# Prompt attention scores: the query's rest against rounded keys alone, as two 64-row products into two banks

### Which function is being tuned?

```python
def fox_attend(q, k, v, cq, ck, q_pos, k_pos):
    s = jnp.einsum("bqhd,bkhd->bhqk", q, k, preferred_element_type=jnp.float32) * (HEAD_DIM ** -0.5)
    bias = jnp.swapaxes(cq, 1, 2)[:, :, :, None] - jnp.swapaxes(ck, 1, 2)[:, :, None, :]
    mask = k_pos[None, :] <= q_pos[:, None]
    p = jax.nn.softmax(jnp.where(mask, s + bias, -jnp.inf), axis=-1)
    return jnp.einsum("bhqk,bkhd->bqhd", p.astype(v.dtype), v)

def sb_attend(q, k, v, q_pos, k_pos):
    z = jnp.einsum("bqhd,bkhd->bhqk", q, k, preferred_element_type=jnp.float32) * (HEAD_DIM ** -0.5)
    mask = k_pos[None, :] < q_pos[:, None]
    log_1m = jnp.where(mask, jax.nn.log_sigmoid(-z), 0.0)
    suffix = lax.cumsum(log_1m, axis=3, reverse=True) - log_1m
    a = jnp.where(mask, jnp.exp(jax.nn.log_sigmoid(z) + suffix), 0.0)
    return jnp.einsum("bhqk,bkhd->bqhd", a.astype(v.dtype), v)
```

### What was edited?

The second score product now multiplies the query's rest with the rounded keys alone, so the product of the two rests is left out. It needs 64 rows of TensorE. So that two such products, in different rows, can go one after the other into two banks, the keys of the second bank lie exchanged in `k_hl`: rounded part in partitions 64 to 127, rest in 0 to 63. In a forgetting head these are the last 512 keys, and its units with one bank (u >= 4) keep two products of 128 rows. In a stick-breaking head every other run of 64 keys is exchanged; each unit is halved over two banks, the mask of the diagonal is added in two halves, the sigmoids read runs of 64 columns from the two banks in turn, and in three heads the units u >= 4 stay in one bank (`one_bank`). VectorE's `prep` takes one operation on 64 partitions for a forgetting head and two for a stick-breaking one.

```diff
@@ -1089,8 +1089,32 @@
                         following = None
                     yield hh, u, ahead, g_ahead, following
 
-        def sc_view(u, n):
+        HALF = HD
+
+        def kind_of(p, g):
+
+            return int(p >= NPAIR) if isinstance(p, int) else g
+
+        def in_halves(ap):
+
+            return ap.rearrange("p (m b c) -> p m b c", b=2, c=HALF)
+
+        def half_major(ap):
+
+            return ap.rearrange("p (b m c) -> p m b c", b=2, c=HALF)
+
+        def one_bank(p, hh, u):
+
+            return u >= 4 and isinstance(p, int) and head_of(p, hh) in (NHEAD // 2, NHEAD // 2 + 1, NHEAD - 1)
+
+        def fox_view(u, n):
             return flat(bank[:, SC + 2 * (u % 2):SC + 2 * (u % 2) + 2, :])[:, 0:n]
+
+        def sb_view(p, hh, u, n):
+            at = SC + 2 * (u % 2)
+            if one_bank(p, hh, u):
+                return in_halves(bank[:, at, 0:n])
+            return bank[:, at:at + 2, 0:n // 2].rearrange("p b (m c) -> p m b c", c=HALF)
 
         def load_twice(sp, dst, src, col, hh, s):
             rows_of = src[0:SEQ, bass.ds(col + hh * HD, HD)].rearrange("(t p) d -> p t d", p=P)
@@ -1195,16 +1219,28 @@
                 else:
                     pe.wait_ge(dpt_moved_act, 2 * NU_D)
                     pe.wait_ge(dpt_moved_dve, 3 * NU_D)
-                for seg in range((n + 511) // 512):
-                    w = min(512, n - seg * 512)
-                    out = bank[:, SC + 2 * (u % 2) + seg, 0:w]
-                    diagonal = seg == i // 4 and g and u < 4
-                    for a in (q_hh, q_ll):
-                        mm = pe.matmul(out, a[:, hh, i * P:i * P + P], k_hl[:, hh, seg * 512:seg * 512 + w],
-                                       start=(a is q_hh), stop=(a is q_ll and not diagonal), skip_group_check=True)
-                    if diagonal:
-                        mm = pe.matmul(out[:, w - P:w], identb[:], mask[1][:], start=False, stop=True,
-                                       skip_group_check=True)
+                toks, at = slice(i * P, i * P + P), SC + 2 * (u % 2)
+                if u >= 4 and not g or one_bank(p, hh, u):
+                    out = bank[:, at, 0:n]
+                    keys = half_major(k_hl[:, hh, :])[:, 0:i + 1] if g else k_hl[:, hh, 0:n]
+                    pe.matmul(out, q_hh[:, hh, toks], keys, start=True, stop=False, skip_group_check=True)
+                    pe.matmul(out, q_ll[:, hh, toks], keys, start=False, stop=True, skip_group_check=True
+                              ).then_inc(sc_ready, 1)
+                    return
+                wide = (n // 2, n // 2) if g else (512, n - 512)
+                outs = [bank[:, at + b, 0:wide[b]] for b in range(2)]
+                diagonal = g and u < 4
+                for b in range(2):
+                    pe.matmul(outs[b], q_hh[:, hh, toks], k_hl[:, hh, b * 512:b * 512 + wide[b]], start=True, stop=False,
+                              skip_group_check=True)
+                for b in range(2):
+                    high = slice(b * HD, b * HD + HD)
+                    mm = pe.matmul(outs[b], q_ll[high, hh, toks], k_hl[high, hh, b * 512:b * 512 + wide[b]], start=False,
+                                   stop=not diagonal, skip_group_check=True)
+                if diagonal:
+                    for b in range(2):
+                        mm = pe.matmul(outs[b][:, n // 2 - HALF:n // 2], identb[:], mask[1][:, b * HALF:b * HALF + HALF],
+                                       start=False, stop=True, skip_group_check=True)
                 mm.then_inc(sc_ready, 1)
 
             def transpose_p(p, hh, u, g):
@@ -1369,14 +1405,15 @@
                 eng.wait_ge(pv_done, NU * (head_of(p, hh) - 1) + holder(lr + NTR - 8) + 1)
             return turned_p(hh, lr)[:, 0:w], bank[:, turn_at(u, lr, g), 0:w]
 
-        def split_k(act, p, hh, m):
+        def split_k(act, p, hh, m, g):
             h = head_of(p, hh)
             act.wait_ge(prep_tp, 2 * h + m + 1)
             if m == 0 and later(h, 2):
                 act.wait_ge(sc_ready, NU * (h - 1))
             elif m == 0 and h == 0:
                 act.wait_ge(dpv_done, NU_D)
-            act.activation(k_hl[:, hh, 512 * m:512 * m + 512], bank[:, prep_bank(h, m), :], ACT.Copy).then_inc(prep_hi, 1)
+            keys = half_major(k_hl[:, hh, :])[:, 4 * m:4 * m + 4] if g else in_halves(k_hl[:, hh, 512 * m:512 * m + 512])
+            act.activation(keys, in_halves(bank[:, prep_bank(h, m), :]), ACT.Copy).then_inc(prep_hi, 1)
 
         def act_prompt(act):
             def softmax(p, hh, u):
@@ -1392,8 +1429,9 @@
                 k, n = unit_of(p, hh, u), (TP - u) * P
                 wait_unit_free(act, p, hh, u)
                 act.wait_ge(sc_ready, k + 1)
-                act.activation(om[:, u % 4, 0:n], sc_view(u, n), ACT.Sigmoid, scale=-SCALE).then_inc(sig_step, 1)
-                act.activation(pr[:, u % 4, 0:n], sc_view(u, n), ACT.Sigmoid, scale=SCALE).then_inc(s_moved, 1)
+                s = sb_view(p, hh, u, n)
+                act.activation(in_halves(om[:, u % 4, 0:n]), s, ACT.Sigmoid, scale=-SCALE).then_inc(sig_step, 1)
+                act.activation(in_halves(pr[:, u % 4, 0:n]), s, ACT.Sigmoid, scale=SCALE).then_inc(s_moved, 1)
 
             def move_o(h, half):
                 act.wait_ge(pv_done, NU * h + 4 * half + 4)
@@ -1425,7 +1463,7 @@
                     if u == TURN_AT + 1:
                         move_odd(h, 0)
                     if u - 1 in PREP_AT[g] and following:
-                        split_k(act, *following, PREP_AT[g][u - 1])
+                        split_k(act, *following, PREP_AT[g][u - 1], kind_of(following[0], g))
                     if u == MOVE_AT:
                         move_o(h, 0)
                     if not g:
@@ -1471,11 +1509,20 @@
             move_odd(NHEAD - 1, 1)
 
         def dve_prompt(dve):
-            def prep(p, hh, m):
-                h, cols = head_of(p, hh), slice(512 * m, 512 * m + 512)
+            def prep(p, hh, m, g):
+                h = head_of(p, hh)
                 dve.wait_ge(prep_hi, 2 * h + m + 1)
-                dve.tensor_tensor(k_hl[HD:P, hh, cols], bank[HD:P, prep_bank(h, m), :],
-                                  k_hl[HD:P, hh, cols].bitcast(F32), ALU.subtract).then_inc(prep_done, 1)
+                if not g:
+                    low = slice(HD - m * HD, P - m * HD)
+                    dst = k_hl[low, hh, 512 * m:512 * m + 512]
+                    dve.tensor_tensor(dst, bank[low, prep_bank(h, m), :], dst.bitcast(F32), ALU.subtract).then_inc(prep_done, 1)
+                    return
+                for b in range(2):
+                    low = slice(HD - b * HD, P - b * HD)
+                    dst = half_major(k_hl[low, hh, :])[:, 4 * m:4 * m + 4, b]
+                    lows = dve.tensor_tensor(dst, in_halves(bank[low, prep_bank(h, m), :])[:, :, b], dst.bitcast(F32),
+                                             ALU.subtract)
+                lows.then_inc(prep_done, 1)
 
             def maxima(p, hh, u):
                 k, n = unit_of(p, hh, u), (TP - u) * P
@@ -1484,7 +1531,7 @@
                 wait_unit_free(dve, p, hh, u)
                 dve.wait_ge(c_hidden, k + 1)
                 plain_wait(dve, sc_ready, k + 1)
-                dve.tensor_tensor_reduce(pr[:, u % 4, 0:n], sc_view(u, n), c_b[:, hh, 0:n],
+                dve.tensor_tensor_reduce(pr[:, u % 4, 0:n], fox_view(u, n), c_b[:, hh, 0:n],
                                          1.0, LOWEST, ALU.add, ALU.max, rowmax[:, u % 4:u % 4 + 1]).then_inc(s_moved, 1)
                 dve.wait_ge(s_moved, k + 1)
                 dve.tensor_scalar(negmax[:, u % 4:u % 4 + 1], rowmax[:, u % 4:u % 4 + 1], -SCALE, None, ALU.mult
@@ -1554,13 +1601,13 @@
                         b_silu(dve, 0)
                         b_gain(dve, 0)
                     if u in PREP_AT[g] and following:
-                        prep(*following, PREP_AT[g][u])
+                        prep(*following, PREP_AT[g][u], kind_of(following[0], g))
                     if g and u == 4:
                         a_mean(dve, h)
 
             def start():
                 for m in range(2):
-                    prep(0, 0, m)
+                    prep(0, 0, m, 0)
                 dve.wait_ge(u_ready, NPIECE)
                 for u in range(AHEAD):
                     maxima(0, 0, u)
```

More of the change, by code:

```diff
@@ L604, in act_overlap @@
             for m in range(2):
-                split_k(act, 0, 0, m)
+                split_k(act, 0, 0, m, 0)
         def dve_overlap(dve):
```

### Where does the old version spend its time?

One profiled execution on the slowest core, in us unless ns is written; L12 is line 12 of the kernel. 1 busy time (PEld: TensorE's weight loads), 2 busy tenths in 40 slices (PEclk: granted clock), 3 DMA queues, 4 the chain that ended last, 5 costly groups with the idle time before them and its releaser, 6 DMA issues.

```text
span 1054.5 us, 27360 instructions
## 1 busy us (share of the span) xinstructions
PE 1010.6 (96%) x11220; PEld 854.4 (81%) x11220; DVE 663.8 (63%) x982; ACT 463.7 (44%) x912; POOL 281.7 (27%) x293
## 2 busy tenths in 40 slices
PE   6899999999999999999999999999988999999997
PEld 5898778986778888988889888888776888887786
DVE  5657455644676346746457631777777887787487
ACT  5522302221132222332313322777797887887353
POOL 2300000000000001111021110351187566666497
PEclk9999999999999999999999999999999999999999
DMA  6367687698899787788878796874544442421443
GB/s 231 111 240 237 224 324 293 257 359 317 313 337 319 291 304 294 281 335 303 313 307 319 304 268 179 270 170 113 138 101 94 102 107 62 104 65 51 140 160 140
DMA packets 121473, 234.02 MB, mean 222 GB/s; under 512 B 60552, under 2 KB 91272, under 8 KB 103952
## 3 DMA queue, kind: packets, MB, share of 16 engines
q1 hardware_dynamic: 96016, 209.33, 58.7%
q10 hardware_dynamic: 25344, 23.08, 6.4%
HBM read 204.52 MB, written 27.86 MB: 220 GB/s over the span
## 4 chain that ended last, share of the span: by engine, by line
PE 77%; DVE 7%; POOL 5%; issue 5%; ACT 4%; DMA 2%; ACTq 1%; DVEq 0%; POOLq 0%; SPq 0%
PE bank L890 29%; PE bank L877 8%; PE bank L954 7%; PE bank L1000 6%; PE bank L1743 5%; PE bank L1250 5%; PE bank L1226 4%; PE bank L1203 4%; PE bank L983 3%; DVE pr L1487 2%; PE bank L1265 1%; PE bank L1181 1%; DVE om L1498 1%; DMA k_buf<-in_cache_sb_k 1%; POOL o_nat L1918 1%
## 5 line engine op out<-in xcount | busy, mean ns | idle before, releaser
L890 PE MATMUL bank<-w_hi,hT_hi 128*128 128x256 f32 (+1 forms) x896 | 260.7, 291 | 3.5 <-DVE hT_lo L623 2.8
L890 PE MATMUL bank<-w_lo,hT_hi 128*128 128x256 f32 (+1 forms) x896 | 253.2, 283 | 0.5 <-issue 0.5
L890 PE MATMUL bank<-w_hi,hT_lo 128*128 128x256 f32 (+1 forms) x896 | 252.8, 282 | 0.0
L890 PEld LDWEIGHTS bank<-w_hi,hT_hi 128*128 128x128 f32 x896 | 170.6, 190 | 11.6 <-DVE hT_lo L623 5.8
L890 PEld LDWEIGHTS bank<-w_lo,hT_hi 128*128 128x128 f32 x896 | 170.8, 191 | 0.8 <-issue 0.7
L890 PEld LDWEIGHTS bank<-w_hi,hT_lo 128*128 128x128 f32 x896 | 170.6, 190 | 0.1
L537 ACT ACTIVATE u_out<-bank 128x256 f32<-128x256 f32 x112 | 42.9, 383 | 272.0 <-PE bank L890 271.7
L733 DVE STREAM_TRANSPOSE k_buf<-k_buf 128x2048 f32<-128x2048 f32 x64 | 145.3, 2292 | 6.2 <-DMA k_buf<-in_cache_sb_k 5.9
L1608 POOL TENSOR_TENSOR pr<-pr,om 128x1023 f32<-128x1023 f32 (+3 forms) x64 | 94.5, 1484 | 65.4 <-DVE om L1498 49.1
L1226 PE MATMUL bank<-ident,pr 128*128 128x128 f32 x576 | 86.0, 276 | 5.1 <-POOL pr L1608 2.6
L1250 PE MATMUL bank<-pT,v_nat 128*64 128x128 f32 x1152 | 85.5, 279 | 0.0
(11 more groups left out here) (217 smaller groups left out, 1951.0 us busy)
## 6 DMA issues: line engine op xcount, KB each, us to landing
k_buf<-in_cache_fox_k SPq DMA_DIRECT2D x32, 1024.0 KB, 9.0
v_ring<-in_cache_fox_v SPq DMA_DIRECT2D x32, 1024.0 KB, 6.7
k_buf<-in_cache_sb_k SPq DMA_DIRECT2D x32, 1024.0 KB, 9.0
v_ring<-in_cache_sb_v SPq DMA_DIRECT2D x32, 1024.0 KB, 7.0
w_raw<-in_w_in SPq DMA_DIRECT2D x14, 1024.0 KB, 9.0
out<-u_out ACTq DMA_DIRECT2D x72, 128.0 KB, 5.1
q_scratch<-u_out ACTq DMA_DIRECT2D x64, 128.0 KB, 5.4
k_nat<-out SPq DMA_DIRECT2D x32, 256.0 KB, 4.1
```

Of the source, the lines that this page charges most:

```text
L890: mm = pe.matmul(bank[:, U + i % 2, w_cols(c)], a[:, k, hcols(s)], b[c % 2][:, k, w_cols(c)], start=(k == 0 and n == 0), stop=(k == KD - 1 ...
```

### What were the times without the change?

| | |
|---|---|
| time before, median of 3 runs | 1059.9 us (1057.88 to 1062.85) |
| span of the profiled execution (its own time was not kept) | 1054.5 us |
| TensorE products busy (PE), 11220 of them | 1010.6 us, 96% |
| TensorE weight loads busy (PEld) | 854.4 us, 81% |
| VectorE busy (DVE) | 663.8 us, 63% |
| ScalarE busy (ACT) | 463.7 us, 44% |
| GpSimd busy (POOL) | 281.7 us, 27% |
| chain of waits, by engine | PE 77%, DVE 7%, POOL 5%, issue 5%, ACT 4% |

### Faster or slower?

New time over old: 1.0093, so slower.

The changed kernel takes 1068.8 us where the kernel before takes 1059.6 us (medians of 5 runs each): ratio 1.0093, 95% interval 1.0072 to 1.0114, slower by about 9 us. That lies above the predicted range.

The account below looks back on a forecast made before the run. TensorE was to bound the prompt attention partly, beside VectorE's maxima in forgetting heads. Of 12.0 us saved, 4.2, 1.9 and 0.6 us go back; about 1.3 plus 2.0 us survive, 3.3 us: 1056.5 us, range 1050 to 1063 us.

Parts of the forecast that it names:

- What bounds: Prompt attention: TensorE holds nearly the whole chain in stick-breaking heads; VectorE's row maxima hold a quarter in a forgetting head.
- The columns saved: Second score products of two banks running at once: about 4.6 + 7.4 = 12.0 us saved over 16 heads.
- the price of a pair: In 84 pairs of 64-row score products the partner starts an estimated 50 ns late, giving back 4.2 us.
- The sentence on the other side: 64-row products not overlapping, or TensorE draining at shape changes: 12.0 us unsaved, some 6 us added, 1066 us; slower 0.16.
- What was counted as nothing: VectorE's correction in two parts and ScalarE's reads in 64-column runs, both taken to cost nothing.
- The second mask product: Diagonal mask as two products instead of one: 32 more at 0.06 us each, costing 1.9 us.

### Why was the prediction wrong?

**What bounds.** The prediction saw TensorE as the limit in the stick-breaking heads and VectorE's row maxima as a partner in the forgetting heads. That held. In a forgetting head TensorE needed 0.51 us more, and six of the seven distances from head to head grew by 0.12 to 0.20 us only.

**The columns saved.** It counted 12.0 us of columns that two products of 64 rows at once would save, if they overlap. They do: the two start 3 to 4 ns apart, and a pair of 512 columns takes 0.43 us where two products one after the other take 0.46. The Trainium skill, "TensorE: Matmul & The Clock Gate", section "Measured speedup vs the span model", gives about 4 ns for each further tile of a pack; the trace agrees (3 to 4 ns).

**The step that failed: the price of a pair.** The prediction took 50 ns for each of 84 pairs, as an offset of the partner, from the 36 ns of a small tile in a long run of equal tiles. That row holds no change of shape. A pair between products of 128 rows pays one on either side; here the weights of the new shape are loaded only when its own product starts. A product of 64 rows and 64 columns added ahead of each unit started 0.20 us behind the one before it and held up the next by 0.23 us; its twin of 128 rows took 0.02 and 0.11 us. That is 0.3 us for both changes, six times the 50 ns, and 84 times 0.3 us are 25 us of TensorE against 12 us saved. No pair of this kernel can win at that price: the widest saves one product of 512 columns, 0.23 us. The difference, 0.07 us, is what the unit of 1024 keys shows (from 1.03 to 1.09 us); with fewer columns saved it grows (from 0.74 to 0.92 us at 640 keys in a forgetting head).

The 64-row pairs are the main cause of the measured 9 us: with the second products on 128 rows again, and everything else of the change kept, the kernel took 1062.3 us, 0.33% above the one before in place of 0.93%. Part of that gain came with the granted clock, which was 0.994 to 0.997 in its ten runs and 0.987 to 0.994 in the five of the changed kernel. The added products show the price without the rest of the change: 1088.9 us with 64 rows, 1067.0 us with 128. The Trainium skill states the rule in "TensorEngine Tiling (Array Packing)", section "Key Properties": a change of the tiling mode drains TensorE, another tile of the same mode does not. The trace agrees and puts the 0.3 us to it.

The price could be read before the change. In the unchanged kernel the running streams' products with 32 columns of weights stand between full ones, and the weight loads (PEld) idle at both changes:

```profile
303.39 0.19 PEld L877 LDWEIGHTS bank<-hT_lo,w_hi 128*128 128x128 f32 x1
303.94 1.69 PEld L1000 LDWEIGHTS bank<-v_ring,d_pT 128*32 128x32 f32 x64 [0.37 <-issue]
305.82 0.19 PEld L877 LDWEIGHTS bank<-hT_hi,w_hi 128*128 128x128 f32 x1 [0.20 <-issue]
```

There 64 products share one excursion; in the change two do.

**Where the 9 us lie.** The longer units are not the whole way by which the pairs cost time, and they are not the only limit. The table gives, for one profiled execution of each kernel, the us that each stage takes longer than in the kernel before (by the starts in the trace), and the mean granted clock at the start of the prompt's attention.

| stage | the change | second products on 128 rows | change in the forgetting heads alone | short stick-breaking units in one bank | the same, correction cut short |
|---|---|---|---|---|---|
| projections, before the change acts | 4.5 | 0.9 | 0.3 | 1.0 | 1.1 |
| from there to the first head's product with the values | 1.5 | -0.3 | 1.8 | 2.9 | 2.1 |
| the rest of the forgetting heads | 0.8 | 0.4 | 0.7 | 0.8 | 0.5 |
| the stick-breaking heads | 5.7 | 5.2 | 0.2 | 5.6 | 2.9 |
| clock in the 20 us behind the projections (before: 0.91) | 0.83 | 0.91 | 0.83 | 0.74 | 0.83 |

The stick-breaking heads carry most of it. Each of the four in the middle, which halve their short units, became 1.1 to 1.2 us longer: 0.36 us in the wide units, 0.5 us in the short ones and 0.2 us of waiting for VectorE's correction. The start of the forgetting heads carries the next part, and there the clock counts. All four kernels with 64-row pairs in the forgetting heads had a mean clock of 0.74 to 0.83 in that stretch; the kernel before, the one with full rows and the two with the added products had 0.91 to 1.00. With the change in the forgetting heads alone the kernel took 1061.8 us, but the two of its ten runs with a clock of 0.994 took 1058.8 and 1059.2 us, about what the kernel before takes (1058.7). The prediction has no term for the clock.

**The sentence on the other side.** The prediction named two ways to be slower, products that do not overlap or a drain at each change of shape, gave both the same price (12 us not saved, some 6 us of extra products and offsets left), and came to 1066 us; 1068.8 were measured. That the number is near is in part luck: the products do overlap, the drain costs more than they save, and the correction and the clock, which that sum does not have, took their part. It gave slower times 16 chances in 100, too few for a price that it had not read.

**What was counted as nothing.** VectorE's correction of the stick-breaking keys in two operations is not free. It takes 0.84 in place of 0.70 us and ends later than TensorE wants the bank. In the changed kernel TensorE waits 0.2 us a head for it. When the pairs are taken away the wait grows: with full rows it is 0.6 us a head, and the stick-breaking heads stay 5.2 us longer than before. So without any price for the pairs the prediction would most likely still have missed these heads. When the short units were put into one bank, which spares TensorE some 2.7 us, the wait grew from 0.8 to 2.9 us over four heads and the kernel still took 1067.0 us; with the correction cut short as well it took 1063.0 us. ScalarE's reads in runs of 64 columns did cost nothing: its sigmoids take as long as before (1.03 us for 1024 keys).

**What was counted too dear.** The second mask product, 1.9 us in the sum, cost nothing that shows: two half masks fill 0.06 us together, as one whole mask did.

**What stays open.** Why the clock stays at its lower level for longer with the pairs was not tried apart; the change of shape alone does not do it, since with the added products of 64 rows the mean in that stretch was 1.00. Nor is it known how much of the 4.5 us in the projections belongs to the change and how much to the spread of single executions: the clock fell there too, once, in the three kernels that have the pairs in both kinds of heads. And no run has full rows and the short correction together, so what the two limits of the stick-breaking heads cost apart from each other is not measured.

### What carries over to other kernels?

A pack of small tiles has to be priced with both changes of shape around it, about 0.3 us here, and not with the pace inside a long run of packed tiles. Look for a place in the trace where the shape changes already, and read there how much later the next products start; one pair between full products pays only if it saves more than that, so collect many packed products into one excursion or leave them full. When one engine is relieved, ask which wait ends next: here the correction on VectorE took back nearly all that the shorter products gave. And before a loss is put down to the products, compare the granted clock of the runs and ask of each stage how much of the loss lies in it: with the change in the forgetting heads alone, most of the 3 us lay in the first 15 us of the attention, at the lower clock.

### What did the runs show of the hardware that was not expected?

The granted clock followed the kernel. With 64-row pairs in the forgetting heads it was 0.83, 0.83, 0.83 and 0.74 in the 20 us behind the projections, in one execution each of four kernels; without them it was 0.91, 0.91, 1.00 and 1.00 in four others. What TensorE did before the fall was the same in both kinds, to stand idle ahead of the first score product (1.7 us in the kernel before, 1.8 us in the changed one). What it did while the clock was low differed: products of 128 rows in the one, 64-row pairs among them in the other.

A change of shape costs a score product time in the kernel before as well. The products with the values have 64 columns of weights. A 512-column score product behind one of them starts 0.20 us or more after it, and behind a transposition, which has the full shape, 0.03 us after it (by the starts in the trace).

VectorE and GpSimd seem to trade time at the end of a stick-breaking head. In the kernel before, GpSimd's product of 127 elements takes 2.40 us and VectorE's masked scan of 128 takes 0.77 us; in the changed kernel the two take 0.41 and 1.30 us (means of 4 or 5 heads). The operations are the same. That one holds up the other is only argued from these times, and what they contend for was not tried.
